# SSD scan of a diffusion trunk: decay exponents from one 32-row product, the skip D on a diagonal, the two state recurrences run at different distances

## Chip, cores, metric

One Trainium2 chip, all 8 cores; each core runs the same program on its own 1280 tokens and nothing is exchanged between cores. The metric is the device time of one execution, in microseconds (us), of the slowest core.

## The reference

One inference step of a four-layer trunk of width 1024. Layers 0 and 2 mix tokens by a bidirectional Mamba-2 scan (SSD), layers 1 and 3 by a Fourier mixer, and each is followed by a squared-ReLU MLP. Only the SSD scan matters here. For each direction, chunk of 128 tokens, group g (4 of them, 8 heads each):

```
cs = cumsum(dt * A) within the chunk
decay[l, s] = exp(cs[l] - cs[s]) for s <= l, else 0
y_diag = ((C B^T) * decay * dt[s]) @ x
y_off  = exp(cs) * (C @ h_start)
h_next = h_start * exp(cs[last]) + B^T @ (exp(cs[last] - cs) * dt * x)
y = y_forward + y_backward + D * x
out = rmsnorm(y * silu(z), norm_w) @ w_out
```

The final states of the context sequences (256 tokens, so every second chunk) are outputs too.

## The kernel before

Tokens lie along the columns, in 10 chunks of 128. An SSD layer runs these stages on TensorE (PE): mean square of x; the dt projection; z tiles 0 to 5 (`z`); `heads`, which transposes the tables of decay exponents; 24 projection tiles with the depthwise convolution (`project`, `to_tm`); z tiles 6 to 15, with the state recurrence of group 0 beside them; the scan loop; w_out (8 output tiles).

**The scan loop** goes over y = 0 to 39, y = 10 g + chunk. All five engines have written-out orders and meet at semaphores. Per y:

- `seg(u)`, four units a y (two directions, two halves of 4 heads): the exponents cs[l] - cs[s] + log dt[s] of 4 heads are built in a PSUM bank. Before, the tables have 128 rows (high and low bf16 part of 64 head-and-direction values), and a unit takes four products of 128 columns with one-column selectors from `ecol`, one of 512 columns, and one of 512 columns that adds the mask. There are two banks, so `seg(u)` waits for the exponential of unit u - 2.
- `decay(u)` on ScalarE (ACT): the exponential of a unit, 512 columns, from PSUM to `LT`. `mix(u)` on VectorE (DVE) multiplies it by the transposed product C B^T (`CBT`) into `MT`. `y_within(u)` on PE: 4 products with x, accumulated in bank `YB`.
- `y_open(y)`: 4 products that put D * x there (`xD`, a GpSimd (POOL) product a y).
- `y_before(y, d)`: C times the state at the chunk's start (`hst`, bf16) into bank `OB`; `scale_before` on DVE multiplies it by exp(cs); `y_close` adds both directions to `YB` by 8 products with the identity; `gate` on DVE multiplies by silu(z).
- **The state recurrence** of the next group runs inside the loop, both directions: ACT copies the running state from its PSUM bank `HB` to a slot of `hst` (`state_start`); every second one it first copies to `H` for output (`state_keep`); DVE multiplies `HB` by the chunk's decay (`state_decay`); PE adds the chunk's contribution (`state_add`), whose input `xwt` POOL has weighed (`weigh`, L367). One bank a direction, so each step waits for the one before it on three engines.
- `gated_squares` (ACT, then PE) and `weight` (DVE, L1337: the norm weight) run for finished token ranges, in 3 of 10 y.

After the loop: the last squares, 1/rms of the tokens (Ln, Exp on ACT), its broadcast over partitions by fp32 products (`gbc`), then w_out's tiles.

Nearly all PE products are recorded under the helper's line L430, DVE's tensor_tensor under L1126, ACT's copies under L844; the exponential is L1063, POOL's D product L395.

Of the kernel before, what the change touches and what calls it, by code (L numbers as in the profile page):

```python
# [12 lines left out]
T = 1280  # L13
NCH = 10
# [16 lines left out]
CB_ID, CB_ONES, CB_TRIF, CB_TRIB, CB_NEGM, CB_ECOL, CB_ZERO = 0, 128, 256, 384, 512, 1536, 1600  # L31
NCB = 1728
# [10 lines left out]
    "dt_mm", "dtv", "dta", "cum", "cuma", "cumv", "tabv", "taba", "hl_tr", "hlT",  # L43
    "zz", "sz", "pj", "tma", "cva", "cvv", "cvs", "tr", "tm", "cbm", "cbt",
    "seg", "lt", "mt", "ydone", "Y", "xD", "xDm", "hz", "hi", "hbf", "ob", "yo", "xw", "kc", "hb", "ho",
# [5 lines left out]
def emit(before, now):  # L51
# [23 lines left out]
    with contextlib.ExitStack() as st:  # L75
# [15 lines left out]
        ARENA = 209920  # L91
# [34 lines left out]
        ecol = cb[:, CB_ECOL:CB_ECOL + 64]  # L126
# [28 lines left out]
        cshlT = alloc("cshlT", T, BF16)  # L155
        nuhlT = alloc("nuhlT", T, BF16)
# [7 lines left out]
        off[0] = R1 + 20 * 1024  # L164
        xwt = [[alloc("xw%d%d" % (d, q), 512, BF16) for q in range(2)] for d in range(2)]
        Hin = [alloc("Hin%d" % d, 512, F32) for d in range(2)]
        edge_w = place("edge_w", R1 + 20 * 1024, 24 * 38, F32, "p (t a s) -> p t a s", t=24, a=2)
# [16 lines left out]
        cshl = ygT[:, 14, :].rearrange("p (c f) -> p c f", c=10)  # L184
        nuhl = ygT[:, 15, :].rearrange("p (c f) -> p c f", c=10)
# [3 lines left out]
        LT = [alloc("LT%d" % q, 512, BF16) for q in range(2)]  # L189
        MT = [alloc("MT%d" % q, 512, BF16) for q in range(4)]  # L190
        yo = [[alloc("yo%d%d" % (d, q), 512, BF16) for q in range(2)] for d in range(2)]
        xD = [alloc("xD%d" % q, 512, BF16) for q in range(2)]
        sqg = [alloc("sqg%d" % q, 1024, BF16, "p (t l) -> p t l", t=2) for q in range(2)]
        late = off[0]
        off[0] += 4 * 1024
        assert off[0] <= 8 * T * 4 + 8 * T * 2
        gr = place("gr", 8 * T * 4, 512, F32)
        hst_at = [R1 + q * 1024 for q in range(20)] + [late + q * 1024 for q in range(4)]
        hst = [place("hst%d" % q, o, 512, BF16) for q, o in enumerate(hst_at)]
# [13 lines left out]
        free = list(range(24))  # L213
        hslot = {}
        huser = {}
        for s in range(50):
            if s < 40:
                g, k = s // 10, s % 10
                for d, c in ((1, 9 - k), (0, k)):
                    q = free.pop(0)  # L220
                    hslot[g, d, c] = q, huser.get(q)
            if s >= 11:
                g, k = (s - 11) // 10, (s - 11) % 10
                for d in range(2):
                    q = hslot[g, d, k][0]
                    huser[q] = (g, d, k)
                    free.append(q)
# [14 lines left out]
        def chunk_of(d, k):  # L242

            return k if d == 0 else NCH - 1 - k

        def kept(d, k):

            return k % 2 == 1

        def token_part(k):  # L250

            return {3: 0, 7: 1, 9: 2}.get(k)

# [3 lines left out]
        def sp_program(sp):  # L257
# [10 lines left out]
            def states(j):  # L268
# [5 lines left out]
                sp.wait_ge(S["hlT"], at("hlT", j, 1, 2))  # L274
                for d in range(2):
                    ldh = "ld_h%d" % d
                    sp.dma_start(out=Hin[d], in_=init_d[j, d][:, 0:512]).then_inc(S[ldh], tick(ldh, j, 0, by=16))
                for s in range(50):
                    g, k = s // 10, s % 10
                    if g < 4:  # L280
                        gs = slice(g * 512, (g + 1) * 512)
                        if g < 3 and k in (1, 3):
                            d = 0 if k == 1 else 1
                            ldh = "ld_h%d" % d
                            sp.wait_ge(S["hbf"], at("hbf", j, g, d, 0 if d == 0 else 7))
                            sp.dma_start(out=Hin[d], in_=init_d[j, d][:, (g + 1) * 512:(g + 2) * 512]).then_inc(
                                S[ldh], tick(ldh, j, g + 1, by=16))
# [43 lines left out]
        def pool_program(pool):  # L331
# [16 lines left out]
            def ssd(i):  # L348
# [35 lines left out]
                for k in range(NCH):  # L384
                    weigh(0, k)
# [1155 lines left out]
```

## Time and profile before

| | |
|---|---|
| median of 3 runs | 3024.23 us (3022.41 to 3024.75) |
| profiled execution, its own time | 3027.71 us |
| its span (first to last instruction, slowest core) | 3025.9 us |
| spans of the eight cores | 3012.7 to 3025.9 us |
| mean granted TensorE clock, by core | 0.940 to 0.944 of full |
| busy: PE, DVE, ACT, POOL | 2539.8, 1174.6, 1025.0, 533.9 us |
| scan loop of layer 0: first exponential to last gate | 367.3 to 656.9 us |
| scan loop of layer 2 | some 1848 to 2140 us |

Busy times are sums over one core's instructions; they tell how full an engine is, not what sets the end. That is read from the chain of waits, and inside a stage from the order of starts. The granted clock is the share of its full speed (2.4 GHz) that TensorE got.

### The profile page before, as it was taken

To read this page: it belongs to the slowest core of one execution; us is meant where nothing else is said; L and a number is where in the kernel's file an instruction comes from. 1 tells how busy PE (TensorE), PEld (TensorE's weight loads), DVE (VectorE), ACT (ScalarE), POOL (GpSimd) and SP (SyncE) were. 2 spreads that over 40 slices of the span, in tenths; PEclk is the share of its full clock that TensorE was granted. 3 is DMA by queue.
4 is the path that set the end of the run, shared out by engine and by line. 5 is a ranking of instruction groups with operands and counts; after the bars stand their busy time and mean duration, and the time that the engine had idled before them with its cause. 6 is when DMAs were issued, how large, how long until landed. Compare 5 with 4: busy or idle time off the path is not lost.

```text
span 3025.9 us, 45262 instructions; the slowest of 8 cores (3012.7 to 3025.9 us)
## 1 busy us (share of the span) xinstructions
PE 2539.8 (84%) x17006; PEld 1345.0 (44%) x17006; DVE 1174.6 (39%) x1624; ACT 1025.0 (34%) x1307; POOL 533.9 (18%) x542
## 2 busy tenths in 40 slices
PE   0588788887799969899977888888989996979996
PEld 0344444444355524355534444444435552435553
DVE  0366288842332131332123645887333212133202
ACT  0556455530421041522033655655142103142201
POOL 1001444301112100011200015442002210001110
PEclk9799899998799989899988998999989998989998
DMA  9234421107699940299952435111339994025562
GB/s 176 33 49 52 67 71 65 54 25 92 70 115 118 100 93 1 28 117 116 145 78 35 46 52 86 61 54 40 53 49 113 117 100 98 1 28 63 59 60 77
DMA packets 415664, 215.90 MB, mean 71 GB/s; under 512 B 189792, under 2 KB 395744, under 8 KB 415456
## 3 DMA queue, kind: packets, MB, share of 16 engines
q0 software_dynamic: 391840, 151.28, 45.7%
q1 hardware_dynamic: 23616, 61.74, 6.0%
q8 instruction: 144, 2.36, 0.3%
q14 instruction: 64, 0.52, 0.1%
HBM read 332.78 MB, written 31.46 MB: 120 GB/s over the span
## 4 chain that ended last, share of the span: by engine, by line
PE 70%; ACT 10%; issue 8%; DVE 8%; DMA 4%; DVEq 0%; ACTq 0%; POOL 0%; POOLq 0%; SPq 0%
PE pa L430 65%; PE pm L430 5%; DVE arena L1126 4%; DVE arena L1123 2%; DMA arena<-ada_w 2%; ACT arena L865 2%; ACT arena L854 2%; ACT arena L984 2%; ACT arena L1063 1%; DMA arena<-ssd_w_out 1%; DVE arena L1182 1%; ACT arena L844 1%; ACT arena L859 0%; ACT arena L857 0%; DVE arena L1337 0%
## 5 line engine op out<-in xcount | busy, mean ns | idle before, releaser
L430 PE MATMUL pa<-arena 128*128 128x512 bf16 (+3 forms) x14426 | 2385.7, 324 | 226.1 <-DVE arena L1126 93.0
L430 PEld LDWEIGHTS pa<-arena 128*128 128x128 bf16 (+1 forms) x14426 | 1230.6, 100 | 1320.8 <-issue 484.1
L1126 DVE TENSOR_TENSOR arena<-arena 128x512 bf16<-128x512 bf16 (+5 forms) x568 | 419.9, 748 | 533.6 <-ACT arena L888 391.3
L430 PE MATMUL pm<-arena 128*128 128x2 bf16 (+3 forms) x2580 | 239.3, 216 | 236.1 <-DMA arena<-ada_w 71.2
L1123 DVE SCALAR_TENSOR_TENSOR arena<-pa,arena 128x1279 f32<-128x1279 f32 (+2 forms) x160 | 202.4, 1282 | 593.6 <-PE pa L430 505.0
L854 ACT ACTIVATE arena<-arena 128x1280 bf16<-128x1280 f32 x72 | 86.9, 1262 | 803.0 <-PE pa L430 799.2
L888 ACT ACTIVATE arena<-pa 128x1280 f32<-128x1280 f32 x128 | 158.4, 1237 | 412.2 <-PE pa L430 412.2
L430 PEld LDWEIGHTS pm<-arena 128*128 128x128 bf16 x2580 | 130.7, 100 | 335.8 <-issue 299.6
L1063 ACT ACTIVATE arena<-pa 128x512 bf16<-128x512 f32 x320 | 190.8, 598 | 249.5 <-PE pa L430 239.1
L1126 DVE TENSOR_TENSOR arena<-pa,arena 128x512 bf16<-128x512 f32 (+2 forms) x304 | 196.0, 645 | 145.9 <-PE pa L430 145.3
L844 ACT ACTIVATE arena<-pm 128x512 bf16<-128x512 f32 (+2 forms) x370 | 210.1, 595 | 125.0 <-PE pm L430 124.8
L1123 DVE SCALAR_TENSOR_TENSOR arena<-arena 128x256 f32<-128x256 f32 (+3 forms) x210 | 173.9, 878 | 173.3 <-ACT arena L859 107.4
L343 POOL DMA_DIRECT2D arena<-mlp_w x128 | 129.6, 1013 | 565.1 <-PE pa L430 523.7
L343 POOL DMA_DIRECT2D arena<-ada_w x96 | 84.2, 880 | 820.4 <-PE pm L430 608.5
L367 POOL TENSOR_TENSOR arena<-arena 128x512 bf16<-128x512 bf16 x160 | 168.1, 1057 | 298.8 <-PE pm L430 283.5
L1126 DVE TENSOR_TENSOR pm<-pm,arena 128x512 f32<-128x512 f32 x160 | 110.0, 691 | 67.6 <-ACT arena L844 67.1
L343 POOL DMA_DIRECT2D arena<-ssd_w_in x50 | 43.7, 874 | 461.5 <-PE pa L430 381.1
L865 ACT ACTIVATE arena<-arena 128x1024 bf16<-128x1024 f32 (+1 forms) x128 | 99.0, 821 | 24.1 <-DVE arena L1123 22.7
L395 POOL TENSOR_TENSOR arena<-arena 128x512 bf16<-128x512 bf16 x80 | 84.1, 1051 | 117.0 <-PE pa L430 117.0
L971 ACT ACTIVATE arena<-pa,arena 128x1280 f32<-128x1280 f32 x48 | 68.1, 1418 | 58.1 <-PE pa L430 58.1
L984 ACT ACTIVATE arena<-arena 128x1280 bf16<-128x1280 f32 x48 | 60.5, 1261 | 5.6 <-DVE arena L1126 5.6
L945 ACT ACTIVATE arena<-pa 128x1280 bf16<-128x1280 f32 x32 | 39.1, 1235 | 66.5 <-PE pa L430 66.4
(36 smaller groups left out, 285.4 us busy)
## 6 DMA issues: line engine op xcount, KB each, us to landing
arena<-mlp_w POOLq DMA_DIRECT2D x128, 512.0 KB, 8.9
arena<-ada_w POOLq DMA_DIRECT2D x96, 512.0 KB, 7.9
st_out<-arena SPq DMA_DIRECT2D x80, 256.0 KB, 2.0
arena<-ssd_w_in POOLq DMA_DIRECT2D x32, 512.0 KB, 6.2
arena<-xT SPq DMA_DIRECT2D x16, 640.0 KB, 7.7
arena<-ssd_w_out POOLq DMA_DIRECT2D x16, 512.0 KB, 11.9
arena<-dftA SPq DMA_DIRECT2D x16, 512.0 KB, 6.8
x_spill<-arena SPq DMA_DIRECT2D x8, 640.0 KB, 7.8
```

The costliest lines, as they stand in the source:

```text
L343: pool.dma_start(out=dst, in_=src.rearrange("(k p) n -> p k n", p=128)).then_inc(S[w], tick(w, by=16))
L367: pool.tensor_tensor(out=h8(xwt[d][k % 2]), in0=h8(x_tm[g][:, c, :]), in1=perhead(wst, d, c, g), op=ALU.mult).then_inc(S["xw"], tick("xw", ...
L395: pool.tensor_tensor(out=h8(xD[y % 2]), in0=h8(x_tm[g][:, k, :]), in1=d_bc[:, g * 8:(g + 1) * 8].unsqueeze(2).to_broadcast([128, 8, 64]), ...
L430: return pe.matmul(out, lhsT, rhs, start=start, stop=stop, skip_group_check=True)
L844: return act.activation(out=out, in_=in_, func=AF.Copy)
L854: act.activation(out=sqb[k % 2], in_=src[:, k, :], func=AF.Square).then_inc(S["sq"], tick("sq", q, k))
L865: ins = act.activation(out=hT[:, k, r0:r1], in_=tmpf[k % 2][:, r0:r1], func=AF.Identity, bias=mb[:, b_off + k, u:u + 1])
L888: act.activation(out=rt[ft % 2], in_=PA[ft % 2][:, 0:T], func=AF.Relu).then_inc(S["rt"], tick("rt", i, ft))
L984: act.activation(out=out, in_=cvb[t % 2], func=AF.Silu).then_inc(S["cvs"], tick("cvs", j, t))
L1063: act.activation(out=LT[u % 2], in_=SEG[u % 2], func=AF.Exp).then_inc(S["lt"], tick("lt", j, u))
L1123: return dve.scalar_tensor_tensor(out=out, in0=in0, scalar=scalar, in1=in1, op0=op0, op1=op1)
L1126: return dve.tensor_tensor(out=out, in0=in0, in1=in1, op=op)
```

## The change

- `seg(u)`: the tables are laid out anew, in quarters of 32 rows (one direction and half a group each): 8 rows hold the parts of the one summand, 20 rows select the chunk. A unit is now one product of 32 rows and 512 columns, plus the mask product. The tables (`segL`, `segR`) come from staging tiles that DVE blanks by two memsets and 14 small ones, and from 56 transposing products in 16 batches, run between the steps of z tiles 4 and 5 and copied out by ACT and DVE in turn (before: 20 products in 6 batches after z tile 5, copied by DVE).
- `mix` and `MT` take both directions at once: 2 DVE products of 1024 columns a y instead of 4 of 512. `y_within(v)` has 12 products for 4 heads: D through a diagonal tile `diagD`, and the two directions. `y_open`, `xD` and the 40 POOL products for D are gone; POOL builds `diagD` for a group in one product of 1024 columns, 4 times.
- The two directions' recurrences are separate counters n = 0 to 39. Backward runs 10 chunks ahead as before; forward runs two chunks ahead of its use. Beside z stand the 10 backward steps and two forward ones. Where the state starts anew nothing is copied or decayed, and `y_before` is left out; where it comes from the input, the decay reads the loaded tile.
- The norm weight leaves the loop: 16 DVE multiplications of 1280 columns after the last gate, each released to a step of w_out's first tile. The broadcast of 1/rms comes after that tile.

```diff
-                    for hh in range(4):
-                        mm(out[:, hh * 128:(hh + 1) * 128], ecol[:, jj0 + hh:jj0 + hh + 1].to_broadcast([128, 128]),
-                           cshlT[:, ck], hh == 0, False)
-                    mm(out.rearrange("p (h l) -> p h l", h=4), nuhlT[:, ck],
-                       ecol[:, jj0:jj0 + 4].unsqueeze(2).to_broadcast([128, 4, 128]), False, False)
-                    mm(out, ident, negm[d], False, True).then_inc(S["seg"], tick("seg", j, u))
+                    mm(SEG[d], segL[g][rows32, c * 128:(c + 1) * 128], segR[g][rows32, :], True, False)
+                    mm(SEG[d], ident, negm[d], False, True).then_inc(S["seg"], tick("seg", j, u))
...
+                z(4, head_rows)
+                z(5, lambda ki: head_rows(8 + ki))
...
+                        mm(out, xh, diagD[g % 2][:, hl, :], hl < 2, False)
+                        for d in range(2):
+                            ins = mm(out, xh, MT[v % 2][:, d * 512 + hh * 128:d * 512 + (hh + 1) * 128], False, False)
...
 PE, one y
+                    seg(4 * y + 2)
+                    seg(4 * y + 3)
+                    y_within(2 * y)
+                    if y < 39:
+                        y_before(y + 1, 0)
+                    if y < 30:
+                        state_add(1, y + 10)
+                    if y < 39:
+                        seg(4 * y + 4)
+                        seg(4 * y + 5)
+                    y_within(2 * y + 1)
+                    if y >= 2:
+                        gated_squares(y - 2)
+                    if y < 39:
+                        y_before(y + 1, 1)
+                    if y < 38:
+                        state_add(0, y + 2)
+                    y_close(y)
...
 ACT, one y
+                    decay(4 * y + 2)
+                    decay(4 * y + 3)
+                    if y <= 30:
+                        state_keep(1, y + 9)
+                    if y < 30:
+                        state_start(1, y + 10)
+                    if y < 39:
+                        decay(4 * y + 4)
+                        decay(4 * y + 5)
+                        state_keep(0, y + 1)
+                    if y < 38:
+                        state_start(0, y + 2)
+                    if y:
+                        gated_squares(y - 1)
...
 DVE, one y
+                    mix(2 * y + 1)
+                    if y < 30:
+                        state_decay(1, y + 10)
+                    if y:
+                        gate(y - 1)
+                    if y < 39:
+                        scale_before(y + 1, 0)
+                        mix(2 * y + 2)
+                    if y < 38:
+                        state_decay(0, y + 2)
+                    if y < 39:
+                        scale_before(y + 1, 1)
...
 PE, after the loop
+                    linear(ot % 2, wv, 0, 16, 0, ygT, True, True, ("yn", j) if ot == 0 else None).then_inc(
+                        S["wo"], tick("wo", j, ot))
+                    if ot == 0:
+                        pe.wait_ge(S["gst"], at("gst", j))
```

**The order on PE in the loop.** pa0 and pa1 hold the exponent banks, `YB` and `OB`; pm1 and pm0 are the backward and forward state banks; 64x128 are products of `y_within`; a product on pa0 that waits s_lt opens a unit. One y before:

```order
L430 MATMUL pa0<-arena 128x128 [waits s_lt]
L430 MATMUL pa0<-arena 128x128 x3
L430 MATMUL pa0<-arena 128x512 x2
L430 MATMUL pa0<-arena 64x128 [waits s_mt]
L430 MATMUL pa0<-arena 64x128 x3
L430 MATMUL pm1<-arena 128x512 [waits s_xw,s_kc]
L430 MATMUL pa1<-arena 128x512 [waits s_hbf,s_yo]
L430 MATMUL pa0<-arena 128x128 [waits s_lt]
L430 MATMUL pa0<-arena 128x128 x3
L430 MATMUL pa0<-arena 128x512 x2
L430 MATMUL pa0<-arena 64x128 [waits s_mt]
L430 MATMUL pa0<-arena 64x128 x3
```

And after the change, from the start of a y:

```order
L475 MATMUL pa0<-arena 128x512 [waits s_lt]
L475 MATMUL pa0<-arena 128x512
L475 MATMUL pa0<-arena 128x512 [waits s_lt]
L475 MATMUL pa0<-arena 128x512
L475 MATMUL pa1<-arena 64x128 [waits s_yg,s_mt]
L475 MATMUL pa1<-arena 64x128 x11
L475 MATMUL pa1<-arena 128x512 [waits s_hbf,s_yo]
L475 MATMUL pm1<-arena 128x512 [waits s_xw,s_kc]
L475 MATMUL pa0<-arena 128x512 [waits s_lt]
L475 MATMUL pa0<-arena 128x512
L475 MATMUL pa0<-arena 128x512 [waits s_lt]
L475 MATMUL pa0<-arena 128x512
```

The state product (on pm1) stood after the third unit of its y; now it stands after the first two, and the next two units stand behind it.

**The order on ACT.** Exponentials are 128x512 from pa0; copies from pm0 and pm1 are the state's. Before:

```order
L844 ACTIVATE arena<-pm0 128x512 [waits s_hb,s_ob]
L1063 ACTIVATE arena<-pa0 128x512 [waits s_seg,s_mt] x3
L844 ACTIVATE arena<-pm1 128x512 [waits s_hb,s_st_h1]
L844 ACTIVATE arena<-pm1 128x512 [waits s_hb,s_ob]
L1063 ACTIVATE arena<-pa0 128x512 [waits s_seg,s_mt]
```

and after the change:

```order
L882 ACTIVATE arena<-pm0 128x512 [waits s_hb,s_ob]
L1099 ACTIVATE arena<-pa0 128x512 [waits s_seg,s_mt] x2
L882 ACTIVATE arena<-pm1 128x512 [waits s_hb,s_st_h1]
L882 ACTIVATE arena<-pm1 128x512 [waits s_hb,s_ob]
L1099 ACTIVATE arena<-pa0 128x512 [waits s_seg,s_mt] x2
```

Before, the backward copies came after one exponential of their y and the forward ones after the next, then two followed; now each direction's copies come after the two exponentials of its half.

**The order on DVE**, after the change; 128x1024 is `mix`, pm0 and pm1 the state decays:

```order
L1162 TENSOR_TENSOR arena<-arena 128x1024 [waits s_lt,s_ydone]
L1162 TENSOR_TENSOR pm1<-pm1,arena 128x512 [waits s_hbf]
L1162 TENSOR_TENSOR arena<-pa0,arena 128x4x128 [waits s_Y]
L1162 TENSOR_TENSOR arena<-pa1,arena 128x512 [waits s_ob,s_Y]
L1162 TENSOR_TENSOR arena<-arena 128x1024 [waits s_lt,s_ydone]
L1162 TENSOR_TENSOR pm0<-pm0,arena 128x512 [waits s_hbf]
L1162 TENSOR_TENSOR arena<-pa1,arena 128x512 [waits s_ob,s_Y]
```

The decay of a state stands behind the product of its half, which waits for both exponentials.

## Rows read from the trace of the kernel before

**Rows 1.** The page: the chain that ended last, by engine.

```profile
PE 70%; ACT 10%; issue 8%; DVE 8%; DMA 4%; DVEq 0%; ACTq 0%; POOL 0%; POOLq 0%; SPq 0%
```

**Rows 2.** Windows: layer 0's loop; PE, PEld, DVE, ACT, POOL busy, clock.

```profile
367.00:662.00 295.00, 239.84 (x2263) 131.67 (x2265) 225.41 (x388) 161.56 (x285) 103.08 (x98) 0.96 0.23 59
```

**Rows 3.** Timeline of POOL (start, us, operation): D product, one a y.

```profile
389.36 1.04 POOL L395 TENSOR_TENSOR arena<-arena 128x512 bf16<-128x512 bf16 x1 [0.28 <-PE pa L430]
...
462.40 1.23 POOL L395 TENSOR_TENSOR arena<-arena 128x512 bf16<-128x512 bf16 x1 [0.28 <-PE pa L430]
...
588.88 1.04 POOL L395 TENSOR_TENSOR arena<-arena 128x512 bf16<-128x512 bf16 x1 [5.88 <-PE pa L430]
...
640.27 1.04 POOL L395 TENSOR_TENSOR arena<-arena 128x512 bf16<-128x512 bf16 x1 [5.52 <-PE pa L430]
```

**Rows 4.** Groups by form, 380 to 640 us: busy, mean ns, idle before.

```profile
L1126 DVE TENSOR_TENSOR arena<-arena 128x512 bf16<-128x512 bf16 x146 | 91.6, 627 | 51.6 <-ACT arena L1063 50.6 <-PE pa L430 0.7
...
L1126 DVE TENSOR_TENSOR pm<-pm,arena 128x512 f32<-128x512 f32 x58 | 39.9, 689 | 1.4 <-ACT arena L844 1.4
```

**Rows 5.** Timeline inside the loop, two stretches near 489 and 502 us.

```profile
489.32 1.72 PE L430 MATMUL pa<-arena 128*128 128x128 bf16 x22
...
502.15 0.60 ACT L1063 ACTIVATE arena<-pa 128x512 bf16<-128x512 f32 x1 [1.06 <-PE pa L430]
...
502.92 0.43 DVE L1126 TENSOR_TENSOR arena<-arena 128x512 bf16<-128x512 bf16 x1 [0.17 <-ACT arena L1063]
...
506.01 1.04 POOL L367 TENSOR_TENSOR arena<-arena 128x512 bf16<-128x512 bf16 x1 [1.28 <-PE pm L430]
506.23 1.11 DVE L1126 TENSOR_TENSOR arena<-arena 128x512 bf16<-128x512 bf16 x1 [1.17 <-ACT arena L1063]
```

**Rows 6.** Timeline: state steps before the loop, the loop's first exponentials.

```profile
360.01 0.70 DVE L1126 TENSOR_TENSOR pm<-pm,arena 128x512 f32<-128x512 f32 x1 [0.28 <-ACT arena L844]
...
360.86 0.38 PE L430 MATMUL pm<-arena 128*128 128x512 bf16 x1 [0.60 <-DVE pm L1126]
...
361.39 0.60 ACT L844 ACTIVATE arena<-pm 128x512 bf16<-128x512 f32 x1 [0.38 <-PE pm L430]
...
367.30 1.08 ACT L1063 ACTIVATE arena<-pa 128x512 bf16<-128x512 f32 x2
...
370.89 2.65 PE L430 MATMUL pa<-arena 128*128 128x512 bf16 x15 [3.97 <-DVE arena L1126]
```

**Rows 7.** Chain in order of time (start, us): a dense MLP stretch.

```profile
1019.75 69.26 PE pa L430 x384
```

**Rows 8.** Clock: loop's wait at 493 us, then a window; Fourier mixer.

```profile
493.23 3.06 PE L430 MATMUL pa<-arena 128*128 128x512 bf16 x21 [2.19 <-DVE arena L1126]
...
494.50:495.00 0.50, 0.50 (x7) 0.50 (x6) 0.12 (x1) 0.50 (x2) 0.00 (x0) 0.50 0.00 0
...
1124.00:1134.00 10.00, 6.80 (x27) 2.01 (x26) 4.67 (x7) 3.69 (x7) 0.00 (x0) 1.00 0.00 0
1126.64 1.02 PE L430 MATMUL pm<-arena 128*128 128x512 bf16 x4 [0.51 <-DVE arena L1182]
```

**Rows 9.** Timeline of layer 0 ahead of the projections.

```profile
110.59 0.89 DVE L1126 TENSOR_TENSOR arena<-pm,arena 128x512 f32<-128x512 f32 x2 [6.16 <-PE pm L430]
...
141.16 11.26 PE L430 MATMUL pa<-arena 128*128 128x512 bf16 x48 [5.55 <-ACT arena L945]
...
158.95 10.90 PE L430 MATMUL pa<-arena 128*128 128x512 bf16 x48
```

**Rows 10.** Timeline of the end of layer 0's scan.

```profile
655.72 1.14 DVE L1337 TENSOR_SCALAR arena<-arena 128x512 bf16<-128x512 bf16 x4
...
656.94 0.69 DVE L1126 TENSOR_TENSOR arena<-pa,arena 128x512 bf16<-128x512 f32 x1
...
661.22 2.08 PE L430 MATMUL pm<-arena 32*128 32x512 f32 x4 [1.56 <-ACT arena L1105]
...
665.21 44.99 PE L430 MATMUL pa<-arena 128*128 128x512 bf16 x240
```

More of the change, by code:

```diff
@@ new lines, in store @@
+                def store(d, n):
+                    if n % 2:
+                        g, c, sto = n // 10, chunk_of(d, n), "st_h%d" % d
+                        sp.wait_ge(S["ho"], at("ho", j, d, n))
+                        sp.dma_start(out=st_d[c // 2, j, d][:, g * 512:(g + 1) * 512], in_=H[d]).then_inc(
+                            S[sto], tick(sto, j, n, by=16))
+                load(0, 0)
+                load(1, 0)
+                for n in range(9):
+                    store(1, n)
+                    if n == 3:
+                        load(1, 1)
@@ L296, in states @@
+                load(0, 1)
+                for y in range(40):
+                    if y <= 30:
+                        store(1, y + 9)
+                    if y < 39:
+                        store(0, y + 1)
+                    if y % 10 == 3 and y < 20:
+                        load(1, y // 10 + 2)
+                    if y % 10 == 9 and y < 20:
+                        load(0, y // 10 + 2)
+                    if y % 10 == 9:
+                        gy = y // 10
                         sp.wait_ge(S["Y"], at("Y", j, 10 * gy + 9))
@@ L578, in ssd, with z @@
                 zw = [0, None]
-                def z(zt):
+                def z(zt, between=None):
                     if zt % 2 == 0:
@@ L959, in ssd @@
                     for d in range(2):
[L960 removed]
+                        ins = copy(staged(w, d, 0), by_quarter(src, d))
                     ins.then_inc(S["taba"], tick("taba", j, "h%d" % w))
[L962 to L963 removed]
+                sz(2)
+                sz(3)
+                for u in range(0, 8, 2):
+                    head_rows(u)
+                sz(4)
+                for u in range(8, 16, 2):
+                    head_rows(u)
+                sz(5)
                 def conv_open(t):
@@ L1048, in state_start @@
                         act.wait_ge(S["tr"], at("tr", j, 71))
-                    copy(hst[slot], src).then_inc(S["hbf"], tick("hbf", j, g, d, c))
-                for k in range(NCH):
-                    for d in (1, 0):
-                        if k:
-                            state_keep(0, k - 1, d)
-                        state_start(0, k, d)
-                    if k < 8:
-                        sz(8 + k)
+                    copy(hst[slot], Hin[d] if loaded(d, n) else HB[d]).then_inc(S["hbf"], tick("hbf", j, d, n))
```

533 lines of the change are left out of this document (247 added, 286 removed).

## The prediction

> **What bounds the kernel now.** I read the chain of waits first [rows 1]: 70% of it is PE, so PE is followed. The change touches only the two SSD layers, above all their scan loops, each a tenth of the time. The window over the loop of layer 0 [rows 2] shows PE busy 239.8 of 295 us, DVE 225.4, ACT 161.6, at a clock of 0.96: no engine is full, so the orders on three engines and their hand-overs set the loop. Its pace: POOL's D product comes once a y, and ten y take 462.40 - 389.36 = 73.0 us, while the last eight shown, without state steps, take 51.4 us, 6.4 each [rows 3]. The whole loop runs from the first exponential at 367.30 [rows 6] to the last gate at 656.94 [rows 10]: 289.6 us.
>
> **The links** that the sum uses, all at full clock:
> - a PE product of 512 columns streams 0.22 us (384 products, two thirds of them of 512 and one third of 256 columns, in 69.26 us [rows 7]: 128 times 1280 columns, 0.54 us each); alone its result is there after 0.38, and ACT starts 0.15 later (361.24 to 361.39 [rows 6]);
> - products of 128 columns follow each other at 1.72 / 22 = 0.08 us [rows 5];
> - an ACT operation of 512 columns takes 0.60 us, the next starts after 0.49 (two in 1.08 [rows 6]); DVE starts 0.17 after an exponential (502.75 to 502.92 [rows 5]);
> - a state decay takes 0.69 us [rows 4], and PE starts 0.15 after it (360.71 to 360.86 [rows 6]);
> - `mix` of 512 columns takes 0.43 us undisturbed, and 1.11 when it falls on a POOL product [rows 5]; the mean is 0.63 [rows 4]. The decay, also 512 columns but on PSUM, takes 0.69; the difference of 0.26 is what half the rate saves, so the added 512 columns cost 0.26: `mix` of 1024 columns takes 0.69, and the next DVE operation starts 0.60 after its start. Bounds: 0.43 (nothing added) and 0.96 (added at the PSUM rate).
>
> **The loop after.** PE's own work falls. A unit's four products of 128 columns and one of 512 become one of 512; I price it like any of 512 columns, since its columns stream the same (bounds: free, or the 0.38 of one alone). A y then has 8 products of 512 for the exponents (1.73), 24 of 128 for `y_within` (at most 0.08, 1.5 to 1.9), up to 4 of 512 for states (0.86) and 8 of 128 for closing (0.64): 4.7 to 5.1 us. DVE has two mixes, two decays, two scalings and a gate: 4.4; ACT four exponentials and two or four copies: some 3.9. None of these is the pace, for the order now ties one circle twice a y. Each half of a y, from PE's start of its pair of units: the first result at 0.22 + 0.38, exponentials from 0.75 and 1.24, ending 1.84; `mix` from 2.01; the decay, behind it, from 2.61 to 3.30; the state product from 3.45 to 3.67. Only then may PE start the next pair, whose exponentials are the first thing that ACT waits for. `state_start` (ACT, from 1.73 to 2.33) is hidden. Two halves and the closing 0.64 make 7.98 us. In the meantime PE has 1.81 us of other work and stands 1.64 us, twice a y.
>
> Corrections in ten y: in even y a copy for output goes ahead of `state_start`, which ends at 2.82, so that the decay starts at 2.94 and not 2.61: 10 x 0.33 = 3.3. In two halves the state starts anew and the product waits only for that copy (at 2.48, not 3.78): -2.6. In two the decay reads the loaded tile: -0.66. One closing is halved twice: -0.64. Sum 79.8 - 0.6 = 79.2 us for ten y, against 73.0 now; thirty y 237.6. From y = 30 only the forward state is left: 1.81 + 3.67 + 0.64 = 6.1, eight y 49. The last two hold PE work of about 4 each: 8. The start: now PE stands until 3.6 us after the first exponential, and runs at the half clock; with the larger first mix beside POOL's weighing I take 4.5, and 2.5 for the half clock: 7. POOL's diagonal of 1024 columns (some 2.1 us, twice the 1.04 of 512) falls on a mix three times: 2. No other mix meets POOL: a weighing starts when the state product before it ends, at 3.9 of a half, and lasts 1.04; the mixes start at 2.01. Sum 303.6, **+14.0 us** on 289.6.
>
> The same links put on the old order give 6.35 us a y; the one mix disturbed by POOL adds 0.68, together 7.0, and the trace has 6.9 in its ordinary y. So I trust a link to 0.1 us a half; 68 halves a layer make that 7 us a layer, 14 in all.
>
> **The parts that save**, a layer each:
> - The exponent tables. Now z tiles 4 and 5 start at 141.16 and the projections at 158.95 [rows 9]: 17.8, of which the two tiles take 11.0. After: 11.0, 56 transposing products at 0.08 (4.5), and 0.4 for one batch that waits for ACT behind silu: 15.9. **-1.9** (bounds 0, if strided staging writes slow ACT ahead of silu, and -2.5).
> - The memsets, 7168 columns on DVE. At 0.27 us per 512 columns (four multiplications in 1.14 [rows 10]) they take 3.8 us, at the PSUM rate 9.5. DVE stands 6.16 us there [rows 9], and behind that the cumulative sum waits for z tile 1 anyway, some 3.6 more. Cost 0; without that cover up to 3.3.
> - Beside z, 8 forward state products leave: 8 x 0.22 = **-1.7**. Behind z, two state steps of both directions (copies of four, decays in turn) lose a copy and a wait: **-0.7**. They meet no new queue; POOL issues the w_out loads behind the weighing as now.
> - The first unit at the half clock: **-0.4**.
> - After the loop the last gate ends at 657.63. Two squares and their sums over tokens end at about 659.5, and w_out's first tile can start there instead of 665.21 [rows 10]. The norm weight's 16 multiplications of 1280 columns cost at least 0.27 and, in proportion, 0.68 us; one such step of PE takes 0.54, so they are covered, or add 2.2. I take 0, by two points between (0.2 for 256 columns would make 0.5). The broadcast, 4.0 us now at the half clock, moves behind tile 0 and runs warm in 1.7 (0.9 for four streams, 0.8 for the copy between). Tile 1 starts 5.7 - 1.7 = **-4.0** us earlier (bounds -1 and -5). What follows, the DMA for the last tiles too, is released by these tiles and shifts with them.
>
> Sum: -8.7. A layer +5.3, both **+10.6**: 3027.7 becomes 3038.3. The profiled execution is 3.5 us above the median, so the median becomes 3034.8.
>
> **The clock.** After a wait of PE of 2.19 us in the loop the clock fell to half for some us; in the Fourier mixer PE waits 0.51 us for every four products and the clock stays at 1.00 [rows 8]. Waits of 1.64 and 1.97 us lie between, nearer to the first. I take full clock, since the waits of the forecast are shorter than the one that a fall followed. At half clock a half y is longer by 0.81 (second exponential) and 0.22 (state product), a closing by 0.22: 2.3 us a y. TensorE: Matmul & The Clock Gate in the Trainium skill (section "A second HAM failure mode: psum-queue depth-cycling") says the opposite of my choice: short waits of PE between groups of products that cycle through PSUM banks let the clock swing between its two levels and cost throughput. By that rule every y of the kind would pay some of the 2.3 us; by the row of the mixer none does.
>
> **Rivals.**
> 1. The clock falls in the loops (0.20). For: the wait of 2.19 us. Against: the mixer. If one y in five of 60 is at half, +28 us: 3063; if all, +138: 3173.
> 2. The circle is shorter by 0.2 us a half, say because a mix of 1024 columns ends sooner or ACT takes waiting work without a gap (0.20). 68 x 0.2 = 13.7 a layer, so the loop takes what it takes now and the savings stay: 3024.2 - 17.4 = 3007, faster. It decides where the loop takes less than 298 us. For: the bound of 0.43 for a mix. Against: the old order comes out right with these links.
> 3. The work sets the pace (0.10): the products are not held by their own half's decay, because the state is really ready early, as the words "two chunks ahead" say. Then PE's 4.7 us and the 1.4 that PE stands a y now (7.3, of which 239.8 / 295 busy: 5.9) make 6.1, 1.8 less than forecast: 3035 - 60 x 1.8 = 2926. Against it is the order: the forward product for y + 2 stands behind DVE's decay, and that behind this half's mix, however far ahead it is.
>
> **The numbers.** My case has 0.50 and by itself 3015 to 3055: 14 for the links, 6 for the other bounds. A measurement here can tell 0.2%, 6 us, from no change. Of my case 0.02 lie below 3018, 0.13 within 6 us and 0.35 above; rival 1 is slower, rival 3 faster, rival 2 mostly faster (0.16), else same. Faster 0.28, same 0.17, slower 0.55. The range 3000 to 3066 takes in rival 2 and the near part of rival 1; rival 3 and long falls of the clock, under 0.2, are left out.
>
> **What would show it.** In the changed profile: loop of layer 0 near 304 us; odd y of 8.0 and even ones up to 8.6 us; PE standing about 1.6 us before each state product, released by DVE, at a clock near 1; exponentials in pairs 0.5 apart; mixes of 0.69; projections 2 us earlier after z tile 4; w_out's tile 1 some 14 us after the last gate's end. A PE wait at the exponents or at `y_within` instead, or a loop under 298 us, makes the forecast wrong.

## The result, and the profile after

The changed kernel is slower by 6.9%: the ratio of its time to the time before is 1.0689 (95% interval 1.0664 to 1.0715), 3231.3 us in the profiled execution against a median of 3024.5. It rests on the two undisturbed executions of five, 3231.3 and 3234.9 us; the cores of one die or of both were slowed in the other three, 3262 to 3480 us. The spans by core are 3214.7 to 3229.7 us. The direction was forecast, the size was not: +207 us in place of +11, outside the range.

The page of the changed kernel, its span, the chain by engine and the granted clock in 40 slices (tenths of full speed):

```profile
span 3229.7 us, 42300 instructions; the slowest of 8 cores (3214.7 to 3229.7 us)
...
PEclk9799665567799999899989995555698999898998
...
PE 73%; ACT 10%; DVE 7%; issue 7%; DMA 3%; ACTq 0%; DVEq 0%; POOL 0%; POOLq 0%; SPq 0%
```

PE is now 73% of the chain and not 70 [rows 1], with less work in it: the fives and sixes in the clock row are the two scan loops, slices 5 to 9 and 25 to 29. Both loops take some 115 us more, and the rest of the kernel takes less. Three windows of the loop of layer 0 (columns as in [rows 2]: PE, PEld, DVE, ACT, POOL busy, then the clock):

```profile
468.00:483.00 15.00, 10.51 (x74) 4.16 (x73) 7.85 (x13) 7.03 (x13) 3.14 (x4) 0.94 0.36 124
484.00:500.00 16.00, 13.19 (x72) 5.54 (x72) 6.47 (x10) 5.69 (x11) 2.75 (x4) 0.50 0.15 43
360.00:690.00 330.00, 261.79 (x1367) 98.39 (x1367) 131.67 (x206) 131.14 (x229) 69.04 (x64) 0.58 0.18 48
```

Over the thirty y with two states the clock has a mean of 0.58; before it was 0.96 [rows 2]. The reader sees a kernel that swings between the two levels of 2.4 and 1.2 GHz: 72 products are 13.2 us of PE at 0.50, 74 are 10.5 at 0.94. The timeline of PE at both levels:

```profile
473.24 0.38 PE L475 MATMUL pm<-arena 128*128 128x512 bf16 x1 [0.60 <-ACT arena L882]
...
477.64 0.38 PE L475 MATMUL pm<-arena 128*128 128x512 bf16 x1 [1.96 <-DVE pm L1162]
477.86 2.67 PE L475 MATMUL pa<-arena 128*128 128x128 bf16 x25
482.46 0.38 PE L475 MATMUL pm<-arena 128*128 128x512 bf16 x1 [1.94 <-DVE pm L1162]
...
486.92 0.59 PE L475 MATMUL pm<-arena 128*128 128x512 bf16 x1
487.30 4.53 PE L475 MATMUL pa<-arena 128*128 128x128 bf16 x25
492.88 0.59 PE L475 MATMUL pm<-arena 128*128 128x512 bf16 x1 [1.04 <-DVE pm L1162]
493.39 3.54 PE L475 MATMUL pa<-arena 32*128 32x512 bf16 x17
498.63 0.58 PE L475 MATMUL pm<-arena 128*128 128x512 bf16 x1 [1.70 <-DVE pm L1162]
```

The rows on `pm` are the state products. DVE's decay releases them, as forecast: 1.96 and 1.94 us of standing at full clock. A y is 482.46 - 473.24 = 9.22 us there (one full-clock y; forecast 8.0 and 8.6), and behind these waits the clock falls; at half clock a y is 498.63 - 486.92 = 11.7 us (7.98 + 2.3 = 10.3 by the prices of rival 1).

The circle is there link by link. ACT and DVE in the half that ends with the state product of 482.46:

```profile
479.26 1.24 ACT L1099 ACTIVATE arena<-pa 128x512 bf16<-128x512 f32 x2 [1.60 <-PE pa L475]
...
481.01 0.69 DVE L1162 TENSOR_TENSOR arena<-arena 128x1024 bf16<-128x1024 bf16 x1 [2.93 <-ACT arena L1099]
481.62 0.69 DVE L1162 TENSOR_TENSOR pm<-pm,arena 128x512 f32<-128x512 f32 x1
```

The mix of 1024 columns takes 0.69 and the decay starts 0.61 after it, as worked out; PE starts 0.15 after the decay ends at 482.31. Only the exponentials miss: two take 1.24 and not 1.09. The timeline of PE's weight loads tells why; the 32-row products start with theirs:

```profile
478.71 0.10 PEld L475 LDWEIGHTS pa<-arena 128*128 128x128 bf16 x1 [0.23 <-issue]
479.03 0.09 PEld L475 LDWEIGHTS pa<-arena 32*128 32x128 bf16 x1 [0.23 <-issue]
479.35 0.10 PEld L475 LDWEIGHTS pa<-arena 128*128 128x128 bf16 x1 [0.23 <-issue]
479.67 0.37 PEld L475 LDWEIGHTS pa<-arena 128*64 128x64 bf16 x12 [0.23 <-issue]
```

The loads are 0.32 us apart, though each product streams for 0.22 [rows 7]: 0.10 more for each of the eight exponent products of a y. The load of 0.10 us does not run beside the product ahead of it.

Elsewhere the change gave more than was forecast. The first exponential starts at 357.82 and not at 367.30 [rows 6]: -9.5 us (forecast -4.7). The end of the layer gave less; its timeline:

```profile
762.31 0.69 DVE L1162 TENSOR_TENSOR arena<-pa,arena 128x512 bf16<-128x512 f32 x1 [2.87 <-PE pa L475]
...
763.18 7.49 DVE L1406 TENSOR_SCALAR arena<-arena 128x1280 bf16<-128x1280 bf16 x16 [0.18 <-DVE arena L1162]
763.92 12.36 PE L475 MATMUL pa<-arena 128*32 128x256 bf16 x52 [1.72 <-ACT arena L1114]
...
776.22 1.13 PE L475 MATMUL pm<-arena 32*128 32x512 f32 x4
...
778.77 2.55 PE L475 MATMUL pa<-arena 128*128 128x512 bf16 x13
```

The norm weight's 16 steps take 7.49 us, 0.47 each, and stand in nobody's way. But PE takes 12.36 us for the last four squares and w_out's tile 0: sixteen times the 0.54 of [rows 7] and four streams of 256 columns, 0.11 each, would be 9.1, so some 3 us go to half clock (it is 0.75 from 764 to 776 us). Tile 1 starts 778.77 - 763.00 = 15.8 us behind the last gate's end. Before, five tiles in a row took 44.99 us from 665.21 [rows 10], 9.0 each, so tile 1 started at 674.2, 16.6 behind its gate: -0.8 us in place of -4.0.

### The profile page after: what moved, and what is told of

It reads as the page before. It is cut to its first block, busy times and chain, and to the rows that moved or that the text cites. A ratio compares the mean times of both kernels' runs of the same rounds, so it can differ in the third digit from the quotient of the medians.

```text
span 3229.7 us, 42300 instructions; the slowest of 8 cores (3214.7 to 3229.7 us)
## 1 busy us (share of the span) xinstructions
PE 2707.4 (84%) x16026; PEld 1330.1 (41%) x16026; DVE 1074.8 (33%) x1404; ACT 1024.3 (32%) x1291; POOL 464.2 (14%) x470
## 4 chain that ended last, share of the span: by engine, by line
PE 73%; ACT 10%; DVE 7%; issue 7%; DMA 3%; ACTq 0%; DVEq 0%; POOL 0%; POOLq 0%; SPq 0%
PE pa L475 67%; PE pm L475 6%; DVE arena L1159 2%; DVE pm L1162 2%; ACT arena L882 2%; DMA arena<-ada_w 2%; ACT arena L892 2%; ACT arena L903 2%; ACT arena L1031 2%; ACT arena L1099 1%; DVE arena L1162 1%; DVE arena L1218 1%; DMA arena<-ssd_w_out 1%; ACT arena L897 0%; ACT arena L895 0%
## 5 line engine op out<-in xcount | busy, mean ns | idle before, releaser
L475 PE MATMUL pa<-arena 128*128 128x512 bf16 (+2 forms) x13386 | 2537.2, 354 | 138.7 <-ACT arena L903 38.6
L475 PEld LDWEIGHTS pa<-arena 128*128 128x128 bf16 (+2 forms) x13386 | 1206.4, 108 | 1375.0 <-issue 589.0
L1162 DVE TENSOR_TENSOR arena<-arena 128x1024 bf16<-128x1024 bf16 (+4 forms) x408 | 336.2, 839 | 862.3 <-ACT arena L926 389.9
L475 PE MATMUL pm<-arena 128*128 128x2 bf16 (+3 forms) x2640 | 266.4, 222 | 359.0 <-DVE pm L1162 148.6
L403 POOL TENSOR_TENSOR arena<-arena 128x512 bf16<-128x512 bf16 x160 | 167.1, 1048 | 689.8 <-PE pm L475 674.8
L882 ACT ACTIVATE arena<-pm 128x512 bf16<-128x512 f32 (+3 forms) x370 | 211.2, 588 | 143.7 <-PE pm L475 143.5
L1162 DVE TENSOR_TENSOR arena<-pa,arena 128x512 bf16<-128x512 f32 (+2 forms) x288 | 180.2, 645 | 144.0 <-PE pa L475 128.0
L1162 DVE TENSOR_TENSOR pm<-pm,arena 128x512 f32<-128x512 f32 x128 | 88.9, 696 | 75.8 <-ACT arena L882 75.6
L1031 ACT ACTIVATE arena<-arena 128x1280 bf16<-128x1280 f32 x48 | 60.4, 1258 | 5.3 <-DVE arena L1162 5.3
L1221 DVE CAST arena<-pa 128x1280 bf16<-128x1280 f32 x8 | 11.9, 1492 | 110.2 <-PE pa L475 110.2
```

Of the source, the lines that this page charges most:

```text
L403: pool.tensor_tensor(out=h8(xwt[d][n % 2]), in0=h8(x_tm[g][:, c, :]), in1=perhead(wst, d, c, g), op=ALU.mult).then_inc(S["xw"], tick("xw", ...
L475: return pe.matmul(out, lhsT, rhs, start=start, stop=stop, skip_group_check=True)
L882: return act.activation(out=out, in_=in_, func=AF.Copy)
L1031: act.activation(out=out, in_=cvb[t % 2], func=AF.Silu).then_inc(S["cvs"], tick("cvs", j, t))
L1162: return dve.tensor_tensor(out=out, in0=in0, in1=in1, op=op)
```

## The experiments

Three theories of the 200 us. **T1**: the order's circle makes PE stand twice a y, and the standing costs the clock. **T2**: it is the 32-row products, by their exposed loads, by the clock, or both. **T3**: the chain alone costs it, whatever the clock. All changes are to the changed kernel. The table gathers what is read below; "loop" is the time from the first to the last exponential of layer 2 (284.5 us before, 399.6 with the change), "clock" the granted clock from 400 to 560 us, in the loop of layer 0, both on the slowest core.

| kernel | ratio to before (95%) | loop | clock |
|---|---|---|---|
| changed | 1.0689 (1.0664 to 1.0715) | 399.6 | 0.59 |
| e1_fill | 1.025 (1.021 to 1.029) | 329.4 | 0.99 |
| e2_late | 0.9646 (0.9614 to 0.9678) | 239.0 | 1.00 |
| e3_early | 0.965 (0.9619 to 0.968) | 235.6 | 0.95 |
| e4_k128 | 1.0101 (1.0071 to 1.0131) | 307.3 | 0.92 |
| e5_fill32 | 1.132 (1.1288 to 1.1352) | 469.1 | 0.50 |
| e6_both | 0.9649 (0.9608 to 0.9691) | 235.5 | 0.97 |
| e7_both_k128 | 0.9465 (0.9425 to 0.9506) | 212.2 | 1.00 |
| e8_both_end | 0.9627 (0.9604 to 0.965) | 232.6 | 0.97 |
| e9_both_abba | 0.9658 (0.9641 to 0.9676) | 235.6 | 0.96 |
| e10_both_abba_end | 0.9655 (0.9637 to 0.9674) | 244.5 | 1.00 |
| e11_fill_k128 | 1.006 (1.0037 to 1.0083) | 301.1 | 1.00 |

The clock column leaves out both ends of the loop, and there the kernels differ. Over the whole loops of layer 0 and layer 2 the clock is 0.97 and 0.96 in e2, 0.90 and 0.96 in e3, 0.93 and 0.94 in e6, 0.99 twice in e7, 0.93 and 0.96 in e8, 0.85 and 0.94 in e9, 0.89 and 0.88 in e10. The small differences among these runs can only be read with it.

### e1_fill: work for PE in its waits

```diff
+                def filler(n):
+                    for _ in range(n):
+                        mm(PQ, zeros_b, cb[:, 0:512], False, False)
...
                     if y < 30:
+                        filler(6)
                         state_add(1, y + 10)
...
                     if y < 38:
+                        filler(6)
                         state_add(0, y + 2)
```

> The changed kernel with six 128x512 products of zeros added on TensorE ahead of every state product of the loop (while y < 38), where it waits 1.9 to 2.0 us for VectorE; nothing in any chain is taken out. Theory 1 (the loss is the clock, which falls because TensorE stands twice a y; the full-clock y of the trace is 9.2 us): six products are 1.3 us at full clock and fit into the wait, so the loop costs no more work on its chain; the granted clock of the loop rises above 0.9 and the loop from first exponential to last gate shrinks from 404 to about 345 us, the kernel from 3231 to 3110 (3080 to 3150). Theory 2 (the 32-row products, not the waits, are what costs): they are all still there, so clock and time of the loop stay, or the time grows by what the fillers do not hide, 3230 to 3300. Theory 3 (the chain alone costs it): no change, within 1%.

It took 3096, 3098 and 3113 us. The window of this kernel:

```profile
400.00:560.00 160.00, 147.10 (x1017) 62.84 (x1017) 76.57 (x121) 77.55 (x135) 40.39 (x38) 0.99 0.15 53
```

More work and no link shortened, and the kernel is some 130 us faster than the changed one: the clock is back at 0.99, and T3 is out. So some 130 of the 207 us are the clock's, with the exponents in the 32-row form. But 2.5% over the kernel before stay, at full clock; the forecast had 0.35%.

### e2_late and e3_early: the circle cut in two ways

```diff
                     seg(4 * y + 2)
                     seg(4 * y + 3)
+                    if 0 < y < 39:
+                        state_add(0, y + 1)
                     y_within(2 * y)
                     if y < 39:
                         y_before(y + 1, 0)
-                    if y < 30:
-                        state_add(1, y + 10)
-                    if y < 39:
                         seg(4 * y + 4)
                         seg(4 * y + 5)
+                    if y < 30:
+                        state_add(1, y + 10)
                     y_within(2 * y + 1)
...
-                    if y < 38:
-                        state_add(0, y + 2)
                     y_close(y)
```

> Only TensorE's order is changed: the state product of direction 1 goes behind the next pair of exponent products, that of direction 0 behind the first pair of the next y. So no exponent pair stands behind a state product that waits for the decay behind the mix of the half before: the circle of the forecast is cut, with the same work. Theory 1 (circle, then clock): y falls from 9.2 us at full and 11.7 at half clock to 6 to 7 us at a clock above 0.9, the loop to 240 to 290 us, the kernel to 2930 to 3020, below the kernel before. Theory 2 (32-row products and their weight loads hold TensorE back and the clock down): TensorE is as busy and as slow as before, loop 380 to 400, kernel 3190 to 3230.

In e3_early PE keeps its order, ACT and DVE change theirs (the second half of a y likewise):

```diff
+                    if y <= 30:
+                        state_keep(1, y + 9)
+                    if y < 30:
+                        state_start(1, y + 10)
                     decay(4 * y + 2)
                     decay(4 * y + 3)
-                    if y <= 30:
-                        state_keep(1, y + 9)
-                    if y < 30:
-                        state_start(1, y + 10)
...
+                    if y < 30:
+                        state_decay(1, y + 10)
                     mix(2 * y + 1)
-                    if y < 30:
-                        state_decay(1, y + 10)
```

> TensorE's order stays; ScalarE copies the state ahead of the half's two exponentials, and VectorE decays it ahead of the half's mix. The state product then waits for nothing that its own half's exponent pair began. Theory 1: as with the late state products, y 6 to 7.5 us, loop 240 to 300, kernel 2930 to 3040, clock above 0.9. Theory 2: kernel 3190 to 3230, clock of the loop at 0.6 as now.

They took 2917 to 2922 us (e2) and 2916 to 2928 (e3). Either is 3.5% faster than the kernel before and nearly 10% faster than the changed one, with the same instructions. PE's timeline in e2_late:

```profile
442.56 0.38 PE L475 MATMUL pm<-arena 128*128 128x512 bf16 x1
442.87 2.13 PE L475 MATMUL pa<-arena 128*64 128x128 bf16 x17
445.43 0.38 PE L475 MATMUL pm<-arena 128*128 128x512 bf16 x1 [0.43 <-DVE pm L1161]
...
448.55 0.38 PE L475 MATMUL pm<-arena 128*128 128x512 bf16 x1
```

The standing of 1.9 us ahead of a state product has become 0.4, once a y, and a y is 448.55 - 442.56 = 5.99 us. The circle is what ties the changed kernel: cut at PE or at ACT and DVE, it goes. (These two do not tell what the clock and the chain cost apart; e1 does.)

### e4_k128: the exponent product with 128 rows

```diff
-                    mm(SEG[d], segL[g][rows32, c * 128:(c + 1) * 128], segR[g][rows32, :], True, False)
+                    mm(SEG[d], zeros_b, segR[g], True, False)
```

> The 32-row exponent product is a 128-row one (zero weights, the same table as the moving operand), so the decays are those of a table of zeros and not the reference's; order, waits and number of products stay. Theory 1: the weight loads no longer stand between the products (0.22 us apart at full clock in place of 0.32), 0.8 us a y and some 25 to 35 us a layer are gained, but the two waits a y stay and the clock with them: its loop stays below 0.75, kernel 3160 to 3215. Theory 2 (the 32-row form itself lowers the clock): the loop's clock rises above 0.9 and the kernel falls to 3040 to 3110.

3053 to 3063 us, and here my theory failed. (The zero weights leave the decays out, here as in e7 and e11: these three do not compute the reference.) Order, circle and number of products are those of the changed kernel, PE still stands before nearly every state product, and the clock is 0.92:

```profile
460.14 0.38 PE L475 MATMUL pm<-arena 128*128 128x512 bf16 x1 [1.64 <-DVE pm L1162]
...
464.40 0.38 PE L475 MATMUL pm<-arena 128*128 128x512 bf16 x1 [2.24 <-DVE pm L1162]
464.62 3.82 PE L475 MATMUL pa<-arena 128*128 128x128 bf16 x25
469.65 0.38 PE L475 MATMUL pm<-arena 128*128 128x512 bf16 x1 [1.22 <-DVE pm L1162]
```

Waits of 1.6 to 2.2 us, as long as those of the changed kernel, are not enough to keep the clock down: the 32-row form has a part in it. The clock still falls behind a long wait: the 25 products behind the 2.24 us take 3.82 us, those behind the 1.64 take 2.25 (from 456.25). But it is back soon, where the changed kernel stays at half for most of its loop. The zero weights are a second difference to the changed kernel, so this run alone does not settle which it is.

### e5_fill32: the same fillers with 32 rows

```diff
-                        mm(PQ, zeros_b, cb[:, 0:512], False, False)
+                        mm(PQ, zeros_b[0:32, :], cb[0:32, 0:512], False, False)
```

> As the run with six products of zeros ahead of each state product, but each of them is a 32-row one (32x512, weights 32x128) in place of a 128-row one; their number, their columns and the waits that they fill are the same. Theory A (the clock answers to whether TensorE stands or streams): as with the 128-row fillers, loop clock above 0.9, kernel 3100 to 3125. Theory B (32-row products do little or nothing to hold the clock, as the run without 32-row exponents suggests, whose clock stayed at 0.9 with both waits in place): the loop stays near half clock, the fillers take 0.43 us each, 2.6 us a wait that is 1.0 to 1.7 us long at half clock, and the kernel is slower than the changed one: 3300 to 3420.

3418 to 3429 us, slower than the changed kernel by some 190 us and than e1_fill by some 320, where only the rows of the filler differ. Its window:

```profile
400.00:560.00 160.00, 155.21 (x611) 52.04 (x620) 47.66 (x75) 45.79 (x80) 24.77 (x23) 0.50 0.09 32
```

PE is busy 155 of 160 us, and the clock is 0.50 (0.50, 0.61 and 0.53 on cores 0, 2 and 6). The loop of layer 0 takes 528 us on this core, that of layer 2, at 0.61, 469. So a busy PE is not what holds the clock: products that fill the gaps with 128 rows raise it to 0.99, the same number of the same length with 32 rows lets it lie. Both fillers are zeros, so for them it is the rows; that the same holds for the exponent product of e4 is argued from this and not shown by itself. Where the clock is up (core 2, late in its loop) the loads of six fillers in a row show something else:

```profile
776.38 0.10 PEld L475 LDWEIGHTS pa<-arena 128*128 128x128 bf16 x1 [0.56 <-issue]
776.71 0.97 PEld L475 LDWEIGHTS pa<-arena 32*128 32x128 bf16 x6 [0.24 <-issue]
778.23 0.10 PEld L475 LDWEIGHTS pm<-arena 128*128 128x128 bf16 x1 [0.54 <-issue]
```

All six loads are begun within 0.97 us, less than five streams of 0.22, so each runs beside the product ahead of it. The next of 128 rows comes 1.52 after the first: six streams and 0.2. The 0.1 us is paid where the form changes between 32 and 128 rows. (The six load the same zeros; no run has 32-row products with different weights in a row.)

### e11_fill_k128: both repairs, the circle left in

> The changed kernel's order with its circle, with 128-row exponent products of zero weights (decays not the reference's) and six 128-row products of zeros in each wait: the circle at full clock with no weight load exposed, which is what the forecast of 3035 had worked out. If the forecast's links are right, the loop takes 300 to 310 us and the kernel 3020 to 3045; if the fillers or a link that was overlooked add to it, 3050 and over.

(The diffs of e1_fill and e4_k128 together.) 3038 to 3040 us in four of five executions and 3054 in one, loop 301.1. The window, then PE's timeline:

```profile
400.00:560.00 160.00, 139.58 (x1099) 67.17 (x1118) 84.97 (x132) 79.81 (x147) 45.22 (x42) 1.00 0.17 56
```

```profile
465.70 0.38 PE L475 MATMUL pm<-arena 128*128 128x512 bf16 x1 [0.94 <-DVE pm L1168]
...
473.47 0.38 PE L475 MATMUL pm<-arena 128*128 128x512 bf16 x1 [0.34 <-DVE pm L1168]
```

At full clock and with no exposed load the circle takes 7.77 us here and 8.4 in the y that overlap it (461.44 to 469.81, 469.81 to 478.19), forecast 7.98 and up to 8.6; the kernel lands 3 to 6 us from the forecast of 3035 (3054 once). In its trace the two loops take 31 us more than before (forecast 28) and the rest 19 less (forecast 17). The links were right within that.

### e6_both, e7_both_k128, e8_both_end, e9 and e10: what is left

e6_both is e2_late and e3_early together.

> TensorE's state products late and ScalarE's and VectorE's state steps early, together. Each alone removes the circle and gives a y of 5.99 us with TensorE busy 90% of it, so little is left to gain from waits: y 5.7 to 6.0, the kernel 2900 to 2925. Should either theory of a leftover wait hold (0.45 us before each state product, a y), it is gone here: -0.5 us a y at most, -40 us in all if TensorE were not the bound, so 2880 would show that waits, not products, were left.

2910 to 2919 us: nothing over either alone. The small wait of e2 did cost something at full clock: ten y, from one state product to the same one of the next group, take 60.4 us in e2 (424.98 to 485.38) and 57.2 in e6 (414.41 to 471.57). The clock takes it back: it falls at the end of e6's loop (0.85 from 560 to 595 us, where e2 has 1.00), and the loops of layer 0 are 237.9 (e2) and 238.6 us (e6) long, to the end of the last exponential.

> As the run before it, with 128-row exponent products of zero weights in place of the 32-row ones (decays not the reference's). If TensorE sets the pace of the loop once the circle is gone and each 32-row or mask product is exposed by 0.1 us of weight load, eight of them a y give back 0.8 us: y 5.2 us, 62 us less over both layers, 2840 to 2870. If ScalarE and VectorE (4.9 us and 5 us a y) or their chains set it, less than 20 us: above 2890.

2863 and 2864 us, about 53 less, and a y of 5.58 us (the state products at 484.98 and 490.56) in place of 6.00. Over ten y at full clock it is 53.3 us (411.44 to 464.71) against the 57.2 of e6, so the exposed loads cost 0.4 us a y of the 0.8 that stand in the timeline; the rest is covered by other waits. Forty y in each of the two layers make that some 31 of the 53 us. The other 20 go, as far as the traces tell, with the clock, which over the whole loops is 0.99 here and 0.93 to 0.94 in e6; so the 53 us are not the price of the loads alone.

e9_both_abba puts the second unit's mask ahead of its 32-row product:

```diff
+                    if d:
+                        mm(SEG[d], ident, negm[d], True, False)
+                        mm(SEG[d], segL[g][rows32, c * 128:(c + 1) * 128], segR[g][rows32, :], False, True).then_inc(
+                            S["seg"], tick("seg", j, u))
...
```

> State products late, state steps early, and of each pair of exponent units the second puts its mask product first, so that a pair goes 32-row, mask, mask, 32-row: one of four starts a pair is between products of the same form and weights. The exposed load (0.1 us a start) goes at that start alone if it comes from the change between 32 and 128 rows: 0.2 us a y, 16 us over both layers, and 2895 to 2905 beside 2910 to 2919 of the run with both. If the load is exposed ahead of any product behind a 32-row one or for another reason, or the loop is not bound by TensorE there, within 0.2% of it.

2917 to 2927 us, no gain: not faster than e6. The loads are as expected, the time is not:

```profile
441.36 0.11 PEld L475 LDWEIGHTS pa<-arena 128*128 128x128 bf16 x2 [0.23 <-issue]
441.90 0.09 PEld L475 LDWEIGHTS pa<-arena 32*128 32x128 bf16 x1 [0.42 <-issue]
...
443.98 0.10 PEld L475 LDWEIGHTS pa<-arena 128*128 128x128 bf16 x1 [1.07 <-issue]
```

The two masks take 0.54 in place of 0.64, but the y stays 6.0 us long (state products at 445.98 and 451.97), and ten y at full clock take 57.05 us (424.26 to 481.31) against the 57.2 of e6. PE waits more for VectorE ahead of the closing: 0.94 us in three y on end from 444.01, where e6 has 0.94 in two and then none. So the saving goes into a wait. In layer 2 the loops are 235.5 and 235.6 us long, both at 0.94; that e9 is not faster in all has the clock in it too, which is 0.57 from 357 to 400 us of its layer 0 and 0.86 there in e6.

e8_both_end is e6 with the end of the layer as before the change (`weight(y - 2)` in VectorE's loop, the broadcasts ahead of w_out's first tile).

> State products late and state steps early, and the end of the layer as in the kernel before: the norm weight in the loop, three broadcasts ahead of w_out's first tile. The trace of the changed kernel has tile 1 at 15.8 us behind the last gate's end against 16.6 before, so undoing it costs 0.8 us a layer by that reading, and the loop takes up 16 more VectorE steps of 0.2 to 0.4 us in three y of ten: the time is within 0.2% of the run with both, 0 to 8 us slower. The prediction's own term (4.0 us a layer saved) says 8 us slower.

2909 to 2915 us, within 0.2% of e6: that part of the change brings nothing that can be measured, in line with the -0.8 us of the timeline. e10 puts e8 and e9 together:

> The run before this one, with the end of the layer as in the kernel before (norm weight in the loop, broadcasts ahead of w_out's first tile). Undoing the end changed nothing beside the run with both (2909 to 2915 against 2910 to 2919), so again within 0.2% of its partner: 2890 to 2910. It is the candidate for the fastest.

2917 to 2925 us, like e9, and not the fastest. The fastest kernel that computes the reference is e8, with e2, e3 and e6 beside it: 3.5 to 3.7% under the kernel before.

## Why the prediction was wrong

**The step that failed is the clock**: "I take full clock, since the waits of the forecast are shorter than the one that a fall followed." The waits came as forecast (1.94 and 1.96 us against 1.64 to 1.97), and the clock fell behind them. e1_fill puts this step at some 130 us. It failed in its manner: I looked for a length of wait below which the clock would hold, and set against it a stretch of the Fourier mixer whose products all have 128 rows. What PE does between the waits counts as well: with 128-row exponents the same waits left the clock at 0.92 (e4), and with hardly a gap left, but 32-row products in the gaps, it stayed at 0.50 (e5). The one new kind of product in the change was priced by its columns alone. Rival 1 had the mechanism, at 0.20, with at most 3173 us. It priced a y at half clock at 10.3 us and the trace has 11.7; 8 x 0.11 of that are the loads (0.54 apart at half clock, 483.94 to 484.48, and not 0.43), the rest I have not divided up.

The page TensorE: Matmul & The Clock Gate in the Trainium skill says in its section "A second HAM failure mode: psum-queue depth-cycling" that short idle times between groups of products make the clock swing; the trace of the changed kernel agrees (0.58 over 330 us), and I had given the row of the mixer more weight. The same page of the Trainium skill says in "What's actually happening" that the gate goes by how busy PE has been; e5 shows that this is not the busy time of the profile (97% at 0.50).

**The price of the 32-row product was the second miss.** "I price it like any of 512 columns" left out that a weight load does not run beside a product of the other form: 0.10 us at each change, 0.8 us a y. With the circle, in which each of the four starts of a pair lies, it is what separates e1 from e11, both at 0.99 to 1.00: 329.4 - 301.1 = 28 us a layer, and 1.025 against 1.006, 57 us, in all; my bound of 0.38 a product would have held it. The same page of the Trainium skill says in "The mechanism", in its part on packing small products, that a load runs ahead of products in flight where their row groups differ. Here a 32-row and a 128-row product share rows and the load is exposed (0.32 apart), but six products of 32 rows in the same rows hide their loads (e5), so there sharing rows is not what exposes them; the measurement decides.

**The circle held.** Its order, its releaser and its links were right: e11, with both of these prices taken out, takes 301 us a loop, and 306.5 to the start of the last gate in layer 0, where 304 was forecast. Against the 284.5 before that is +16.6 a layer, forecast +14.0. Rival 2, a shorter circle, did not come. Rival 3 (2926 us, "the work sets the pace") was refused for the right reason, the order; with the order mended, e2_late comes near its time (2917 to 2922).

**The savings**, -8.7 a layer, came to more: all but the loops is 203.6 - 230 = -26 us, -13 a layer. Ahead of the loop they are -9.5 (forecast -4.7) and behind it -0.8: the term of -4.0 was mis-sized, since it took tile 0 at full clock and the broadcast at 1.7 us, which takes 778.77 - 776.22 = 2.55. (The sign that I gave, tile 1 some 14 us behind the gate, did not fit this term either: 16.6 - 4.0 is 12.6.) The surplus ahead of the loop lies in two places of PE's timeline. From z tile 4 to the projections it is 155.36 - 141.85 = 13.5 us and not 17.8, -4.3 for a forecast of -1.9: a step of z with four transposes takes 0.76 us there, 0.54 of it for z, so a transpose costs 0.055 us and not 0.08. And the first 48 products of the projections, 10.90 us before [rows 9], take 8.82 at full clock: -2.1 that no term had. Where the other 3 us of the 13 lie I have not settled.

The sum, by the ratios: e11 is at 1.006, +18 us with everything that was in the forecast; loads 1.025 - 1.006, +57; clock 1.0689 - 1.025, +133. That makes +208.

## What to carry to other kernels

Where a ring of instructions over three engines comes back to PE before PE may go on, cut it at its cheapest place: the state product behind the next pair, or the decay ahead of the mix, was worth 310 us of 3231, with no instruction added or taken out. Price a narrow product (32 rows) by more than its columns: ask what it stands next to, since each change of form cost 0.1 us, and whether the clock still holds, since with 128-row products beside the same waits it was 0.92 and not 0.59. When the clock falls, fill the gaps with something wide as a test: if the time drops though work was added, the clock is the cause.

## What was unexpected of the hardware

- PE busy 155.2 of 160 us and a clock of 0.50 (e5_fill32), where the same gaps filled with products of 128 rows gave 0.99 (e1_fill). With this more, useless work the kernel takes 3096 to 3113 us in place of 3231.
- Weight loads between a 32-row and a 128-row product are exposed: starts 0.32 us apart and not 0.22 at full clock, 0.54 and not 0.43 at half; between two of 32 rows and the same weights they are hidden.
- The two effects depend on the circle: 128-row exponents are worth 5.9 points of the ratio with it (1.069 to 1.010) and 1.8 without it (0.965 to 0.947).
